# A two-layer latent backbone with 64 routed experts: slots for each expert by its rank, in steps of 32 columns, end to end over 46 passes

### What is the reference?

```python
def moe(h, w_router, e_bias, w_gate, w_up, w_down, ws_gate, ws_up, ws_down):
    scores = jax.nn.sigmoid((h @ w_router).astype(jnp.float32))
    biased = scores + e_bias.astype(jnp.float32)
    # the best 4 of 8 groups of experts, then the best 8 experts in them
    ...
    wts = wts / jnp.sum(wts, axis=-1, keepdims=True) * ROUTED_SCALE
    ...
    def expert_block(args):
        tok, wt, e = args
        xb = h[tok]
        a = jax.nn.silu(xb @ w_gate[e]) * (xb @ w_up[e])
        return (a @ w_down[e]) * wt[:, None].astype(h.dtype)
    ...
    routed = jax.ops.segment_sum(out.reshape(n_slots, D), slot_tok, num_segments=T)
    shared = (jax.nn.silu(h @ ws_gate) * (h @ ws_up)) @ ws_down
    return shared + routed
```

### What does the change do?

Places in the ring's order (q) no longer have 128 or 64 columns, but 1 to 6 lanes of 32 columns by rank: ranks 0 and 1 have 128 columns, 2 to 5 have 192, 6 to 13 have 128, 14 to 37 have 96, 38 to 59 have 64 and 60 to 63 have 32. They are laid end to end over 46 passes, so an expert can begin in one pass and end in the next, in an order that spreads loads evenly over lanes. In a pass, a stretch of lanes that is not 1, 2 or 4 lanes at a place that is a multiple of its size is cut into such tiles, each with matmuls of its own. A ring slot is free after the last pass of its expert. The program has room for 38 overflow blocks, and their loop is skipped if there are none.

```diff
 RING = 4
-CYCLES = E // RING
-NP = 3 * CYCLES
-NS = 2 * CYCLES
-OVER = 34
-NBLK = NP + OVER
+LANE = 32
+LANES = P // LANE
+OVER = 38
...
-def rank_of(q):
-
-    cycle, part = divmod(q, RING)
-    return 2 * cycle + part if part < 2 else NS + 2 * cycle + part - 2
-
-
-def lane_of(q):
-
-    cycle, part = divmod(q, RING)
-    if part < 2:
-        return 3 * cycle + part, 0, P
-    return 3 * cycle + 2, 64 * (part - 2), 64 * (part - 1)
+def load_order():
+
+    sizes = [4] * 2 + [6] * 4 + [4] * 8 + [3] * 24 + [2] * 22 + [1] * 4
+    free = {s: [r for r in range(2, E) if sizes[r] == s] for s in (6, 4, 3, 2, 1)}
+    left = [[6, 2]] * 4 + [[4]] * 8 + [[3] * 4] * 5 + [[3, 1]] * 4 + [[2, 2]] * 9
+    order, lanes = [(0, 4), (1, 4)], 8
+    while left:
+        even = E / sum(sizes)
+        group = min(left, key=lambda g: (abs(len(order) + len(g) - (lanes + sum(g)) * even), len(g)))
+        left.remove(group)
+        order += [(free[s].pop(0), s) for s in group]
+        lanes += sum(group)
+    return order
+
+
+ORDER = load_order()
+FIRST = [sum(s for _, s in ORDER[:q]) for q in range(E + 1)]
+NP = FIRST[E] // LANES
+NBLK = NP + OVER
 
 
 def lanes_of(n):
 
-    return [(q, *lane_of(q)[1:]) for q in range(E) if lane_of(q)[0] == n]
+    tiles = []
+    for q in range(E):
+        lane, end = max(FIRST[q], n * LANES), min(FIRST[q + 1], (n + 1) * LANES)
+        while lane < end:
+            at = lane % LANES
+            size = next(s for s in (4, 2, 1) if at % s == 0 and lane + s <= end)
+            tiles.append((q, at * LANE, (at + size) * LANE))
+            lane += size
+    return tiles
+
+
+def last_pass(q):
+
+    return (FIRST[q + 1] - 1) // LANES
...
-        n, lo, hi = lane_of(q)
-        small[:, C_RANK + q] = rank_of(q)
-        small[:, C_BASE + q] = n * P + lo
-        small[:, C_CAP + q] = hi - lo
+        small[:, C_RANK + q] = ORDER[q][0]
+        small[:, C_BASE + q] = FIRST[q] * LANE
+        small[:, C_CAP + q] = ORDER[q][1] * LANE
...
                 if q >= RING:
-                    sp.wait_ge(sem(f"gu_m_{l}"), lane_of(q - RING)[0] + 1)
+                    sp.wait_ge(sem(f"gu_m_{l}"), last_pass(q - RING) + 1)
...
                 if q >= RING:
-                    sp.wait_ge(sem(f"y_mm_{l}"), 2 * lane_of(q - RING)[0] + 2)
+                    sp.wait_ge(sem(f"y_mm_{l}"), 2 * last_pass(q - RING) + 2)
...
-            with eng.Fori(0, FEW // 2) as i:
-                pair(i)
+            with eng.If(nov > 0):
+                with eng.Fori(0, FEW // 2) as i:
+                    pair(i)
...
             pe.wait_ge(sem(f"xt_out_{l}"), n * 2 + 2)
-            for s, turn, lo, hi in lanes:
+            for s, turn in {s: turn for s, turn, lo, hi in lanes}.items():
                 pe.wait_ge(sem(f"wgu{s}_{l}"), turn * 32)
...
-            for s, turn, lo, hi in lanes:
+            for s, turn in {s: turn for s, turn, lo, hi in lanes}.items():
                 pe.wait_ge(sem(f"wd{s}_{l}"), turn * 16)
...
-                    block = [(OVER_SLOT[p], i + CYCLES + 1, 0, P)]
+                    block = [(OVER_SLOT[p], i + E // RING + 1, 0, P)]
```

### What did one profiled run look like?

How to read it: one execution, slowest core, us unless ns; L and a number is a source line. 1 busy time by engine, 2 the same in 40 slices (tenths; PEclk the granted TensorE clock), 3 DMA queues, 4 the chain that set the end, 5 groups by cost and what they waited for, 6 DMA issues and landing times.

```text
span 2525.2 us, 21978 instructions
## 1 busy us (share of the span) xinstructions
PE 2228.7 (88%) x7644; PEld 1070.6 (42%) x7644; DVE 884.7 (35%) x1470; ACT 445.8 (18%) x886; POOL 232.5 (9%) x220
## 2 busy tenths in 40 slices
PE   3798889979999999996579999999799999999964
PEld 0444455534444444443245445445344444444421
DVE  1524444461111111110668668665511111111107
ACT  1103332111111111110122212211011111111111
POOL 0000000001111111111001000000011111111110
PEclk8998889989999999997789999999899999999987
DMA  9632441339999999984731111033299999999928
GB/s 377 243 108 101 144 147 57 150 120 398 421 413 400 409 396 380 393 323 176 267 121 46 46 34 46 0 113 150 96 365 421 413 414 393 381 393 393 370 96 299
DMA packets 156872, 632.19 MB, mean 250 GB/s; under 512 B 22985, under 2 KB 44609, under 8 KB 105058
## 3 DMA queue, kind: packets, MB, share of 16 engines
q1 hardware_dynamic: 127684, 563.72, 57.2%
q0 software_dynamic: 29088, 67.16, 6.9%
HBM read 610.32 MB, written 59.27 MB: 265 GB/s over the span
## 4 chain that ended last, share of the span: by engine, by line
PE 56%; DMA 26%; DVE 10%; issue 3%; SPq 2%; ACT 1%; POOLq 0%; POOL 0%; DVEq 0%; ACTq 0%; PEldq 0%
DMA arena<-in_w_up 21%; PE ps L1314 16%; PE ps L1333 7%; PE ps L1762 5%; PE ps L856 4%; PE ps L553 3%; PE ps L1814 3%; PE ps L1835 2%; PE ps L1305 2%; PE ps L746 2%; DVE token_major L1623 1%; PE ps L395 1%; DMA arena<-in_w_mod 1%; PE ps L1776 1%; PE ps L1261 1%
## 5 line engine op out<-in xcount | busy, mean ns | idle before, releaser
L1314 PE MATMUL ps<-arena 128*64 128x512 f32 (+1 forms) x1616 | 503.6, 611 | 44.2 <-DMA arena<-in_w_up 40.6
L1333 PE MATMUL ps<-arena 128*128 128x512 f32 (+1 forms) x1064 | 369.2, 599 | 4.8 <-ACT arena L1387 3.3
L1314 PEld LDWEIGHTS ps<-arena 128*64 128x64 f32 (+1 forms) x1616 | 195.7, 161 | 306.7 <-issue 304.6
L1437 DVE TENSOR_TENSOR arena<-arena,ps 128x256 f32<-128x256 f32 x101 | 61.7, 611 | 747.0 <-ACT arena L1383 747.0
L1479 POOL DMA_INDIRECT arena<-h_rows,arena x101 | 103.1, 1021 | 1359.9 <-PE ps L1305 685.2
L1314 PE MATMUL ps<-modulation_rows,arena 128*128 128x512 f32 x512 | 225.1, 592 | 0.1
L1333 PEld LDWEIGHTS ps<-arena 128*128 128x128 f32 (+1 forms) x1064 | 135.0, 165 | 168.7 <-issue 166.8
L1443 DVE COPY arena<-ps 128x512 f32<-128x512 f32 x101 | 69.9, 692 | 302.2 <-PE ps L1333 302.2
L1762 PE MATMUL ps<-features_major,arena 128*128 128x512 f32 x384 | 167.8, 593 | 0.0
L1383 ACT ACTIVATE arena<-ps 128x256 f32<-128x256 f32 x101 | 38.9, 385 | 724.1 <-PE ps L1314 724.1
L1484 POOL DMA_INDIRECT expert_rows<-arena x101 | 100.8, 998 | 446.9 <-DVE arena L1443 442.3
(11 more groups left out here) (303 smaller groups left out, 2168.8 us busy)
## 6 DMA issues: line engine op xcount, KB each, us to landing
arena<-in_w_down SPq DMA_DIRECT2D x133, 1024.0 KB, 19.5
arena<-in_w_gate SPq DMA_DIRECT2D x101, 1024.0 KB, 10.1
arena<-in_w_up SPq DMA_DIRECT2D x101, 1024.0 KB, 20.2
arena<-in_w_mod SPq DMA_DIRECT2D x24, 2048.0 KB, 9.3
modulation_rows<-in_w_gate SPq DMA_DIRECT2D x32, 1024.0 KB, 12.5
modulation_rows<-in_w_up SPq DMA_DIRECT2D x32, 1024.0 KB, 22.9
features_major<-expert_rows SPq DMA_DIRECT2D x44, 512.0 KB, 6.1
arena<-in_w_in_c SPq DMA_DIRECT2D x12, 1024.0 KB, 5.1
```

The lines of the kernel that those rows point to most:

```text
L1314: mm = pe.matmul(ps[lo:hi, 2 + p, :].rearrange("p (h f) -> p h f", h=2), EXT[p][:, k, lo:hi], WGU[s][:, :, k, :], start=k == 0, stop=k == ...
L1333: mm = pe.matmul(ps[lo:hi, 5 + h, :], EAT[p][:, k, lo:hi], WD[s][:, k, h * 512:(h + 1) * 512], start=k == 0, stop=k == 1)
```

### How long did it take before?

| | us |
| --- | --- |
| median of 3 runs | 2555.69 |
| lowest and highest | 2548.22, 2559.33 |
| the profiled execution, its own time | 2526.98 |
| its span | 2525.2 |
| TensorE busy in the span | 2228.7 (88%) |
| mean DMA rate over the span | 265 GB/s |
| granted TensorE clock, mean | 0.939 |

### What did the forecast say?

The expert loop was taken as bound by DMA engines (97% busy) and TensorE (417 of 438 us) together, counted 0. Overflow gave 2555.7 - 110 = 2445.7 us; allowing a quarter of one remaining block (about 29 us) made 2453, range 2428 to 2520.

### Faster or slower?

Change in run time: +7.7%.

The kernel after took 2738.26 us (median, 2733.79 to 2749.58) against 2551.95 us for the kernel before: ratio 1.0765, 95% interval 1.0722 to 1.0807. It is 186 us slower, where about 100 us less were forecast. The profiled execution has a span of 2732.0 us against 2525.2 us.

A forecast was written before the change was run, and what follows sets the result against it.

The forecast's parts named there:

- the overflow: Serial blocks behind each layer's last fixed pass: 66 us in layer 0 and 44 in layer 1, 110 us saved if none remains.
- tiles of 32 columns should not lengthen a pass: Expert loop matmuls: 32-column tiles overlap, as line 395's 384 matmuls of 716 ns fill only 56.6 us; no added time.
- The loop counted as 0: Expert loop: fewer gathers may give 0 to 5 us a layer, experts straddling passes may cost as much; counted 0.
- The other side: Smaller capacities leave eleven overflow blocks instead of five, about 14 us for each more: 2640 us; slower given 0.08.

### Why was the prediction wrong?

**The main cause of the outcome.** The change cuts 14 of the 46 passes of a layer in tiles of 64, 32 and 32 columns, and in such a pass the tiles of 64 and of 32 columns do not run side by side on TensorE: they take turns. Such a pass took 15.88 us for gate and up and 7.94 us for down, where any pass of equal tiles took 6.87 to 7.02 and 3.44 to 3.58 us. That is 13.2 us a pass, 28 passes, 370 us of TensorE time by the pass times, against 110 us forecast to be saved on the overflow. With the same layout, and each mixed pass cut in four tiles of 32 instead, gate and up took 7.00 us, TensorE was busy 344 us less (2150.8 for 2494.5 us) and the kernel took 2416.2 us: ratio 0.9504 to the kernel before, against 1.0765 with the mix. With the mix alone put into the kernel before, that one went from 2544.5 to 2889.2 us in one run.

The Trainium skill, TensorEngine Tiling (Array Packing), section Key Properties, says that changing the tiling mode, and not just the tile, drains TensorE. The traces agree: weight loads of the other width start 1.00 and 0.98 us after those before them (684.50, 685.50, 686.48 us), when the two matmuls before them, 0.86 us, are through, and each change costs 0.134 us, by the 1.88 us that went when the matmuls were sorted by width and 14 changes fell away. The larger part of the loss is not that cost but the lost overlap: of 15.88 us about 2 are changes, and the rest is two runs of 7 us, one for each width, as the 14.00 us of the sorted order show.

**The step that failed: "tiles of 32 columns should not lengthen a pass".** It was argued from a row of an earlier stage (line 395): 384 matmuls of 32 columns, 716 ns each, in 56.6 us of busy time. That row shows that tiles of 32 run beside tiles of 32, and this holds: 64 such matmuls took 7.00 us, four tiles in the time of one. The row says nothing of a tile of 64 beside tiles of 32, and no row of the kernel before did, since its shared passes had two tiles of 64. The diff did show the mix: `size = next(s for s in (4, 2, 1) ...)` cuts a stretch of three lanes in 2 and 1. The term was put at 0 and was 370 us of TensorE time.

**The loop counted as 0: wrong in the kernel as changed, and on the careful side without the mix.** TensorE was busy 417 of 438 us in the steady stretch beside DMA engines at 97%, so it had some 5% to give before it set the time. In the first part of both loops, where the mixed passes lie close together, it was busy 459.00 of 459.00 us and the DMA share fell to 0.66 and 0.64. From the first gate and up matmul to the combine's first load, layer 0 took 746.1 us instead of 656.0, layer 1 751.9 instead of 636.8: together 205 of the 207 us by which the spans differ. Freed of the mix, with each mixed pass in four tiles of 32, the loops alone took 573.6 and 577.4 us against 584.2 and 584.7 us before, 18 us less, where 0 to 10 us had been allowed and 0 counted. In that form experts over pass borders did not starve the loads, since the DMA engines were busy for 1.00 of a steady stretch. How the 18 us divide between four passes fewer to gather, two a layer, and the more even order was not tried alone; with the same way of laying out, but 50 passes a layer and steps of 64 columns, the loops took 591.7 and 591.1 us.

**The overflow: right.** The forecast took the 5 overflow blocks for experts just above 128 columns, which 192 hold, and put 66 + 44 = 110 us on them. None was left (736 transposes, 92 passes). With capacities in steps of 64 and the same four ranks at 192 the kernel took 2443.6 us for 2549.4 us, 106 us less. The stretches from the last fixed down projection to the combine's first load were 115 us shorter, and the loops, with two passes more each, 14 us longer.

**The other side.** The forecast saw a slower kernel only through more overflow blocks, at 2640 us. The time came out slower by a way that it did not name, and over 200 us above the top of its range, 2520 us.

### What carries over to other kernels?

When small matmuls share TensorE's columns, give all tiles that are in flight together the same width, even if that means more instructions: four tiles of 32 took 7.00 us where 64 + 32 + 32 took 15.88. No other pair of widths was tried. A row that shows overlap shows it for its own mix of shapes, so list the shapes that the change puts side by side and look for a row with that very pair; where none exists, allow for the serial sum. And when two resources are near their limits together, as TensorE at 95% and the DMA engines at 97% here, extra time on either soon shows nearly in full (the same mix put into the kernel before made TensorE busy for 409 us more and the span 362 us longer), while time taken off one shows only down to the other.

### What did the runs show of the hardware that was not expected?

- Tiles of 64 and of 32 columns in one pass ran in turns of 0.99 us per k, in two kernels with different layouts: 15.88 us for 48 matmuls in both.
- A change of width between 64 and 32 columns cost 0.134 us (15.88 - 14.00 us over 14 changes; for down 7.94 - 7.40 us over 4).
- That tiles of 32 columns overlap was expected. How fully was not known: with four tiles and weight loads of about 110 ns each, 64 matmuls took 7.00 us, against 6.87 us for 16 of 128 columns.
